# A decoder trunk of two layers: first norm by token tile, first weights in four parts, and other orders of products in four places

## The chip, the cores and the metric

The kernel runs on one core of a Trainium2 chip. What counts is the device time of one execution in microseconds, as the median of several runs. The core's engines are TensorE (PE; PEld is its loading of the stationary operand), VectorE (DVE), ScalarE (ACT), GpSimd (POOL) and SyncE (SP), which issues nearly all DMAs. All arithmetic is in float32.

## The reference

There are 256 tokens of width 1024 and two layers. Each layer does

```
h = rms_norm(x, attn_norm);  x = x + mixing_layer(h)     # dilated and sparse attention, 8 + 8 heads of 64
h = rms_norm(x, ffn_norm);   x = x + hierarchical_moe(h) # 4 groups x 4 experts of 1024 -> 512 -> 1024
gate = sigmoid(rms_norm(x, ple_norm) @ w_ple_gate)
x = x + gate * (p @ w_ple_proj)
```

and a last `rms_norm` follows, where `rms_norm(x, g) = x / sqrt(mean(x*x) + 1e-6) * g`. In `mixing_layer`, `h @ w_in` gives queries, keys and values of all branches; for the compressed branch, blocks of 32 tokens (every 16) of two of the key and value groups go through a two-layer perceptron with gelu, and the queries attend to the 15 compressed keys. In `hierarchical_moe` each token picks the best of 4 groups and in it the best 2 of 4 experts; its output is the sum of these experts' outputs with softmax weights. Every token must take the experts that the logits name, so the routing needs the finished sum of attention and residual.

## The kernel before, in words

Tokens lie in two tiles of 128 (`t` = 0, 1) and the width in 8 blocks of 128 (`k`). `x[:, t, :]` has tokens on partitions. The products want the width on partitions, so a normalised tile is turned by PE (a transpose of 128x128 is a product with the identity, which lies in the table tile `tab`) into PSUM and copied from there with the norm's gain into `hT`.

Weights stream from memory in pieces of up to 2 MB, always in one order: 10 pieces for attention (the first, `P_KCV`, holds the columns for compressed keys, compressed values and two further 128-column groups), 48 for the eight pairs of experts (gate, up and down in two halves each), and 2 for the last gate. They go into a ring of 6 slots and, in the expert stage, 3 more in memory that attention no longer needs. SP issues them in order (`load_piece`, L387); a piece waits until the piece before it in its slot has been used up (`piece_used`, which PE counts up). `arrived(i)` makes PE wait for a piece.

The order of the work on every engine is written out by hand, and engines wait for each other by counting semaphores. PE's order (`pe_layer`) is what sets the sequence:

- **Start (layer 0).** SP issues `x` in one DMA, the tables, the small vectors (`small`, with gains), the first piece, then `cost_parts` and the other pieces. DVE squares tile 0 and ACT tile 1 (L1217, L955), DVE makes the mean of both (L1221), POOL raises it to the power -0.5 (L1151), and both engines scale their tile (L1223, L957). PE turns tile 0, then tile 1 (`turn`, L488); two tokens tiles share a bank, so the copies to `hT` (L963, L1230) wait for the second tile. Then come the products with `P_KCV`: `features` for three blocks of 128 weight columns with 256 tokens as the moving operand (L505), and `tokens` for the fourth block and each token tile (L512).
- **Layer change.** For layer 1, the next norm is done tile by tile while the last gate of layer 0 is still running. PE runs all four blocks for tile 0 (L527, then L512), then turns tile 1 (`turn_next`, L474), waits for its copy into `hT` (DVE L1636, ACT L1143), and runs the four blocks for tile 1.
- **Compressed keys.** After `P_QA` PE turns the perceptron's hidden units (L598), waits for DVE's copy (L1289), does 12 small products (L603, L607), then the value product of token tile 0 with `P_VA`, 8 products of 512 columns (`tokens`, L512).
- **Routing.** PE computes the router's logits (L751, L756), then two of four products with `w_ple_proj` (`embed(0)`, `embed(2)`, two k-steps of 512 columns each, L764) while DVE works out the choices. Then it ranks the tokens of each expert by a product with a triangular matrix (L774, L775) and counts them (L778). DVE makes from the ranks the matrix `pick` (L1467, L1477), which PE needs to gather the tokens of the first pair (`gather`, L785).
- **Last pair of a layer.** In pair 7, PE runs gate and up (L831), then scatters pair 6's output back to the tokens (`scatter`, 4 products of 512 columns, L794), turning the activation (L805) between the third and the fourth. Before the fourth it waits for ACT's copy of the turned activation (L1081), since both use PSUM bank 4. Then it turns the pick matrix (L811) and runs the down product (L870).

Of the kernel before, what the change touches and what calls it, by code (L numbers as in the profile page):

```python
# [14 lines left out]
P = 128  # L15
# [29 lines left out]
RING = 6  # L45
# [5 lines left out]

FIRST_LATE = 4
# [102 lines left out]
class Chain:  # L155
# [10 lines left out]
    def wait(self):  # L166
# [4 lines left out]
    ple_in=16, sq_act=4, sq_dve=2, ms_ready=4, rstd_ready=4, xn_dve=1, xn_act=3,  # L171
    turned=3 * KT // 2, hT_act=3 * KT // 2, hT_dve=3 * KT // 2, kcv_out=1, qb_out=1, kb_out=1, qa_out=1, ka_out=1,
# [11 lines left out]


FIRST = dict(sq_act=1, sq_dve=1, ms_ready=1, rstd_ready=1, xn_dve=1, xn_act=1, turned=KT // 2, hT_act=KT // 2,
             hT_dve=KT // 2)


def build_trunk(nc, x_in, small_in, parts_in, table_in, fgain_in, w_in, w_out, w_ck1, w_cv1,  # L190
# [3 lines left out]
    with ctx:  # L194
# [137 lines left out]
        def sem(name):  # L332
# [5 lines left out]
        x_in_sem, table_sem, fgain_sem, out_sem = sem("x_in"), sem("table"), sem("fgain"), sem("out_s")  # L338
        small_sem = sem("small_in")

        names = """ple_in sq_act sq_dve ms_ready rstd_ready chain_dve xn_dve xn_act turned hT_act hT_dve kcv_out qb_out kb_out qa_out ka_out cmp_out va_out
# [8 lines left out]
            ple_q ple_kept ple_z ple_th ple_x padded fin_half fin_sum fin_rstd fin_x fin_dve fin_act""".split()  # L350
# [4 lines left out]
        def cum(l, name, n):  # L355

            return PER_LAYER[name] * l + n - (FIRST.get(name, 0) if l else 0)
# [71 lines left out]
        def sp_layer(sp, l):  # L429
# [7 lines left out]
            if l < DEPTH - 1:  # L437
                for i in range(RING):
                    if i == RING - 2:

                        sp.wait_ge(s["hT_act"], cum(l, "hT_act", 3 * KT // 2))
                        sp.wait_ge(s["hT_dve"], cum(l, "hT_dve", 3 * KT // 2))
                        sp.wait_ge(s["ple_q"], cum(l, "ple_q", 4))
                        sp.dma_start(small[:], small_in[(l + 1) % DEPTH]).then_inc(small_sem, 16)
# [11 lines left out]
        def pe_layer(pe, l):  # L456
# [24 lines left out]
            def turn(event, src):  # L481


                for t in range(TT):
                    pe.wait_ge(s["xn_act" if t else "xn_dve"], cum(l, "xn_act" if t else "xn_dve", event + 1))
                    for k in range(KT):
                        at = (k % 2) * SEQ + t * P
                        m = nc.tensor.transpose(ps[:, k // 2, at:at + P], src[:, t, k * P:(k + 1) * P], ident)  # L488
                        if t == TT - 1 and k % 2 == 1:
                            m.then_inc(s["turned"], 1)  # L490
# [5 lines left out]

            if l == 0:
                turn(0, xn)
                pe.wait_ge(small_sem, 16 * l + 16)
                turned_in(0)  # L500
# [8 lines left out]
            def tokens(bank, c, w, col, n, t):  # L509

                for k in range(KT):
# [4 lines left out]
            arrived(P_KCV)  # L516
            w = slot8(P_KCV)
            if l == 0:
                features(4, 0, w, 0)
                features(4, SEQ, w, P).then_inc(s["kcv_out"], 1)  # L520
                features(5, 0, w, 2 * P)
                tokens(6, 0, w, 3 * P, P, 0)
                tokens(6, P, w, 3 * P, P, 1).then_inc(piece_used, 1)
            else:
                def tile_features(bank, c, col, t):
                    for k in range(KT):
                        m = mm(ps[:, bank, c + t * P:c + (t + 1) * P], w[:, k, col:col + P],  # L527
                               hT[:, k, t * P:(t + 1) * P], start=(k == 0), stop=(k == KT - 1))
                    return m
# [3 lines left out]
                for t in range(TT):  # L533
                    if t:
                        turn_next(l - 1, 1)
                        pe.wait_ge(s["nx_hT_dve"], cum(l - 1, "nx_hT_dve", 3))
                        pe.wait_ge(s["nx_hT_act"], cum(l - 1, "nx_hT_act", 4))
                    tile_features(4, 0, 0, t)
                    m = tile_features(4, SEQ, P, t)
                    if t:  # L540
                        m.then_inc(s["kcv_out"], 1)
                    tile_features(5, 0, 2 * P, t)
                    m = tokens(6, t * P, w, 3 * P, P, t)
                m.then_inc(piece_used, 1)
# [55 lines left out]
            m.then_inc(s["hid_turned"], 1)  # L600
            pe.wait_ge(s["hidT_ready"], cum(l, "hidT_ready", 1))
# [9 lines left out]
            arrived(P_VA)  # L611
            w = slot8(P_VA)
            pe.wait_ge(s["qb_dve"], cum(l, "qb_dve", 1))
            pe.wait_ge(s["qb_act"], cum(l, "qb_act", 1))
            tokens(0, 0, w, 0, 512, 0).then_inc(s["va_out"], 1)
# [129 lines left out]
            for k in range(KT):  # L745
                if k in (0, KT // 2):
                    n = KT // 2 + (4 if k else 2)
# [12 lines left out]
            def embed(n):  # L760
# [9 lines left out]
            embed(2)  # L770
# [8 lines left out]
            m.then_inc(s["counted"], 1)  # L779

# [16 lines left out]
            pe.wait_ge(s["xn_act"], cum(l, "xn_act", 3))  # L797
# [16 lines left out]
            def pair(j):  # L814
# [981 lines left out]
```

## Time and profile before

| what | value |
|---|---|
| time, median of 3 runs | 846.44 us (846.41 to 848.15) |
| the profiled execution's own time | 848.07 us |
| its span on the core | 846.3 us |
| PE busy in the span | 816.4 us, 96% |
| DVE, ACT, POOL busy | 270.0, 148.4, 18.5 us |
| share of the chain that ended last | PE 92%, DVE 3%, issue 2%, ACT 2%, DMA 1% |
| moved by DMA | 262.10 MB, mean 310 GB/s |

The span runs from the first instruction on the core to the last; the execution's own time also holds what lies around it. The chain of work that ended last is followed backwards from the last instruction, at each step to what released it, or to the instruction ahead of it on its engine. Busy time of PE counts from an instruction's start to a modelled end, so instructions that follow each other closely overlap in it. One float32 product shows as two PE instructions, a transpose as one.

### The profile page before, as it was taken

Reading aid. Unit: us, or ns where it says so; the run is one execution under the profiler, and the core shown is the slowest. Engines: PE = TensorE matmul, PEld = TensorE weight load, DVE = VectorE, ACT = ScalarE, POOL = GpSimd, SP = SyncE. Lnnn points to the kernel's source line nnn. Section 1 sums busy time; section 2 is a strip of 40 time slices with the busy share of each in tenths; the row PEclk is TensorE's granted clock in tenths of the full one; section 3 lists DMA queues with packets and bytes.
Section 4 is the critical chain, followed back from the end, with each engine's and each line's share of the span. In section 5 each row is a group of like instructions: output and inputs, shape, how many; then the busy total and the mean of one; then the engine's idle time right before and its main releaser. Section 6 shows DMA issues by size and latency. Waiting matters only on the chain.

```text
span 846.3 us, 10194 instructions
## 1 busy us (share of the span) xinstructions
PE 816.4 (96%) x4164; PEld 440.2 (52%) x4164; DVE 270.0 (32%) x862; ACT 148.4 (18%) x402; POOL 18.5 (2%) x25
## 2 busy tenths in 40 slices
PE   5999999999999999999999999998999999999996
PEld 4888564444444434434488865544443344434342
DVE  2410592232121233233242118714211222413234
ACT  2010392200001000001211008702000010000111
POOL 0000000000001010000000000000000000100000
PEclk9999999999999999999999999999999999999999
DMA  9985315849999999999535832094999999999901
GB/s 379 385 316 194 133 54 198 329 189 425 426 431 425 427 425 425 430 427 422 210 145 199 351 137 101 1 379 168 372 424 430 428 422 431 424 426 427 415 9 50
DMA packets 21201, 262.10 MB, mean 310 GB/s; under 512 B 3005, under 2 KB 3005, under 8 KB 5536
## 3 DMA queue, kind: packets, MB, share of 16 engines
q1 hardware_dynamic: 18848, 254.72, 72.8%
q10 hardware_dynamic: 1152, 5.24, 1.6%
q0 software_dynamic: 1152, 1.46, 0.5%
q8 instruction: 34, 0.56, 0.3%
q14 instruction: 15, 0.12, 0.0%
HBM read 259.95 MB, written 4.19 MB: 312 GB/s over the span
## 4 chain that ended last, share of the span: by engine, by line
PE 92%; DVE 3%; issue 2%; ACT 2%; DMA 1%; POOL 0%; POOLq 0%; DVEq 0%; ACTq 0%
PE ps L831 26%; PE ps L870 13%; PE ps L505 12%; PE ps L785 7%; PE ps L698 7%; PE ps L512 5%; PE ps L924 5%; PE ps L794 4%; PE ps L651 2%; PE ps L764 2%; PE ps L527 1%; PE ps L677 1%; PE ps L568 1%; PE ps L636 1%; PE ps L805 1%
## 5 line engine op out<-in xcount | busy, mean ns | idle before, releaser
L831 PE MATMUL ps<-ring,work 128*64 128x512 f32 x736 | 160.7, 592 | 0.0
L831 PEld LDWEIGHTS ps<-ring,work 128*64 128x64 f32 x736 | 52.7, 137 | 104.1 <-issue 103.6
L505 PE MATMUL ps<-hT,ring 128*128 128x256 f32 x464 | 102.8, 384 | 1.2 <-DVE hT L1230 1.2
L505 PEld LDWEIGHTS ps<-hT,ring 128*128 128x128 f32 x464 | 88.9, 193 | 14.6 <-issue 2.4
L785 PEld LDWEIGHTS ps<-work,hT 128*128 128x128 f32 x512 | 59.0, 191 | 13.2 <-issue 13.2
L785 PE MATMUL ps<-work,hT 128*128 128x128 f32 x512 | 62.6, 278 | 1.7 <-DVE work L1477 1.7
L870 PE MATMUL ps<-ring,work 128*64 128x512 f32 x288 | 64.0, 596 | 0.0
L698 PE MATMUL ps<-ring,hT 128*128 128x512 f32 x128 | 57.2, 597 | 0.0
L924 PE MATMUL ps<-ring,hT 128*128 128x512 f32 x128 | 55.4, 592 | 0.0
L870 PE MATMUL ps<-work 128*64 128x512 f32 x224 | 49.8, 595 | 0.0
L1017 ACT ACTIVATE work<-work 128x128 f32<-128x128 f32 x96 | 42.8, 449 | 11.7 <-DVE work L1305 11.7
L512 PE MATMUL ps<-ring,hT 128*128 128x128 f32 (+2 forms) x192 | 44.8, 389 | 0.0
L1586 DVE COPY work<-ps 128x512 f32<-128x512 f32 x16 | 11.1, 693 | 99.0 <-PE ps L870 99.0
L924 PEld LDWEIGHTS ps<-ring,hT 128*128 128x128 f32 x128 | 24.2, 190 | 30.1 <-issue 30.1
L1575 DVE TENSOR_TENSOR work<-work,ps 128x512 f32<-128x512 f32 x16 | 11.0, 690 | 88.5 <-PE ps L831 88.5
L870 PEld LDWEIGHTS ps<-ring,work 128*64 128x64 f32 x288 | 19.8, 137 | 36.9 <-issue 36.4
L794 PE MATMUL ps<-work 128*128 128x512 f32 x80 | 36.9, 600 | 1.4 <-ACT work L1081 1.4
L1079 ACT ACTIVATE work<-ps 128x512 f32<-128x512 f32 x16 | 9.6, 598 | 158.6 <-PE ps L831 158.6
L698 PEld LDWEIGHTS ps<-ring,hT 128*128 128x128 f32 x128 | 23.5, 190 | 26.6 <-issue 26.5
L1571 DVE SCALAR_TENSOR_TENSOR work<-work,ps 128x512 f32<-128x512 f32 x16 | 11.0, 690 | 81.2 <-ACT work L1079 81.2
L1081 ACT ACTIVATE work<-ps 128x512 f32<-128x512 f32 x16 | 9.6, 598 | 151.2 <-PE ps L805 151.2
L831 PE MATMUL ps<-costs,work 128*64 128x512 f32 x160 | 36.0, 592 | 0.0
(208 smaller groups left out, 747.3 us busy)
## 6 DMA issues: line engine op xcount, KB each, us to landing
ring<-w_expert_up_dram SPq DMA_DIRECT2D x24, 2048.0 KB, 22.7
ring<-w_expert_gate_dram SPq DMA_DIRECT2D x22, 2048.0 KB, 19.7
ring<-w_expert_down_dram SPq DMA_DIRECT2D x18, 2048.0 KB, 28.5
work<-w_expert_down_dram SPq DMA_DIRECT2D x14, 2048.0 KB, 22.3
ring<-w_in_dram SPq DMA_DIRECT2D x10, 2048.0 KB, 11.8
costs<-w_expert_gate_dram SPq DMA_DIRECT2D x6, 2048.0 KB, 25.8
ring<-w_out_dram SPq DMA_DIRECT2D x4, 2048.0 KB, 8.7
work<-w_expert_gate_dram SPq DMA_DIRECT2D x4, 2048.0 KB, 19.4
```

Source lines behind the costliest of these rows:

```text
L505: m = mm(ps[:, bank, c:c + SEQ], w[:, k, col:col + P], hT[:, k, :], start=(k == 0), stop=(k == KT - 1))
L512: m = mm(ps[:, bank, c:c + n], hT[:, k, t * P:(t + 1) * P], w[:, k, col:col + n], start=(k == 0), stop=(k == KT - 1))
L651: m = nc.tensor.transpose(ps[:, 2 + j % 2, c:c + P], pr[:, j % BUF_W, c:c + P], ident)
L698: m = mm(ps[:, 4 + 2 * t + half, :], hT[:, k, t * P:(t + 1) * P], slot8(P_WO0 + half)[:, k, :], start=(k == 0), stop=(k == KT - 1))
L764: m = mm(ps[:, PLE_BANKS[n], :], pT[:, k, t * P:(t + 1) * P], ple_w[:, k, half * 512:(half + 1) * 512], start=(k == 0), stop=(k == 1))
L785: m = mm(ps[:, 2 + k // 4, (k % 4) * P:(k % 4 + 1) * P], rows[:, t, k * P:(k + 1) * P], pick[:, t, :], start=(t == 0), stop=(t == 1))
L794: mm(ps[:, SCATTER_BANKS[n], :], pickT[:, t, :], y[:, half * 512:(half + 1) * 512], start=True, stop=True).then_inc(s["scattered"], 1)
L831: m = mm(ps[a * CAP:(a + 1) * CAP, b, :], xg[:, k, a * CAP:(a + 1) * CAP], w2[:, a, kp, :], start=(k == 0), stop=(k == KT - 1))
L870: m = mm(ps[a * CAP:(a + 1) * CAP, 5 + half, :], actT[:, f, a * CAP:(a + 1) * CAP], w2[:, a, f, :], start=(f == 0), stop=(f == FT - 1))
L924: m = mm(ps[:, n, :], hT[:, k, t * P:(t + 1) * P], w[:, k, :], start=(k == 0), stop=(k == KT - 1))
L1017: A(pr[:, j % BUF_W, c:c + n], cost[:, j % BUF_S, c:c + n], ACT.Exp, scale=-1.0, bias=low[:, j, t:t + 1], accum_out=den[:, j, t:t + 1]).th ...
L1586: V.tensor_copy(y[:, 512:1024], ps[:, 6, :]).then_inc(s["y_dve"], 1)
```

## The change

Five things are changed; what is computed stays the same.

1. In layer 0 the norm is done by token tile. `x` comes in two DMAs, with the tables between them; each engine takes half the width of each tile (ACT the first 512, DVE the rest): square tile 0, square tile 1, then scale tile 0, scale tile 1. POOL's power is taken for each tile by itself. PE turns ten times the identity into an unused bank when the tables are in (`WARM`), then tile 0 into two banks of its own; DVE copies one bank in one instruction, ACT the other in four.
2. The first piece's columns lie in memory as four blocks of 128 one behind the other, in both layers. In layer 0 SP loads the four blocks in four DMAs with a semaphore each, and `cost_parts` after them.
3. Both layers now use the same order for this piece: blocks 0, 1, 2 for tile 0, the transposes of tile 1, block 3 for tile 0, then four blocks for tile 1. Layer 0's products so have 128 moving columns, as layer 1's had.
4. The first two k-steps of the value product run before the wait for the hidden units' copy; in the last pair the activation is turned after the second scatter; the second k-step of `embed(2)` runs after ranking and counting.
5. Semaphore counts follow; the first norm has semaphores of its own.

```diff
+            def turn_first(t):
+
+                pe.wait_ge(s["st_xn_act"], t + 1)
+                pe.wait_ge(s["st_xn_dve"], t + 1)
+                for k in range(KT):
+                    m = nc.tensor.transpose(ps[:, 2 * t + k // 4, (k % 4) * P:(k % 4 + 1) * P],
+                                            xn[:, t, k * P:(k + 1) * P], ident)
+                    if k % 4 == 3:
+                        m.then_inc(s["st_turned"], 1)
...
+            w4 = home(l, P_KCV).rearrange("p (b k n) -> p b k n", b=4, k=KT)
+
+            def kcv_block(t, b):
+
+                if l == 0 and t == 0:
+                    if b < 3:
+                        pe.wait_ge(kcv_in[b], 16)
+                    else:
+                        arrived(P_KCV)
+                cols = slice(t * P, (t + 1) * P)
+                bank, c = ((4, 0), (4, SEQ), (5, 0), (6, 0))[b]
+                for k in range(KT):
+                    wk, hk = w4[:, b, k, :], hT[:, k, cols]
+                    m = mm(ps[:, bank, c + t * P:c + (t + 1) * P], *((wk, hk) if b < 3 else (hk, wk)),
+                           start=(k == 0), stop=(k == KT - 1))
+                return m
+
             if l == 0:
+                for i in range(WARM):
+                    nc.tensor.transpose(ps[:, 7, (i % 4) * P:(i % 4 + 1) * P], ident, ident)
+                turn_first(0)
+                pe.wait_ge(s["st_hT_dve"], 1)
+                pe.wait_ge(s["st_hT_act"], 4)
             else:
+                arrived(P_KCV)
                 pe.wait_ge(s["nx_hT_dve"], cum(l - 1, "nx_hT_dve", 2))
                 pe.wait_ge(s["ple_x"], cum(l - 1, "ple_x", 3))
+            for b in range(3):
+                kcv_block(0, b)
+            if l == 0:
+                turn_first(1)
+            else:
+                turn_next(l - 1, 1)
+            kcv_block(0, 3)
+            if l == 0:
+                pe.wait_ge(s["st_hT_dve"], 2)
+                pe.wait_ge(s["st_hT_act"], 8)
+            else:
+                pe.wait_ge(s["nx_hT_dve"], cum(l - 1, "nx_hT_dve", 3))
+                pe.wait_ge(s["nx_hT_act"], cum(l - 1, "nx_hT_act", 4))
+            kcv_block(1, 0)
+            kcv_block(1, 1).then_inc(s["kcv_out"], 1)
+            kcv_block(1, 2)
+            kcv_block(1, 3).then_inc(piece_used, 1)
...
+            arrived(P_VA)
+            w = slot8(P_VA)
+            pe.wait_ge(s["qb_dve"], cum(l, "qb_dve", 1))
+            pe.wait_ge(s["qb_act"], cum(l, "qb_act", 1))
+            tokens(0, 0, w, 0, 512, 0, 0, 2)
...
-            tokens(0, 0, w, 0, 512, 0).then_inc(s["va_out"], 1)
+            tokens(0, 0, w, 0, 512, 0, 2).then_inc(s["va_out"], 1)
...
+            def embed(n, parts=(0, 1)):
                 t, half = n // 2, n % 2
-                for k in range(2):
+                for k in parts:
                     m = mm(ps[:, PLE_BANKS[n], :], pT[:, k, t * P:(t + 1) * P],
                            ple_w[:, k, half * 512:(half + 1) * 512], start=(k == 0), stop=(k == 1))
-                m.then_inc(s["ple_q"], 1)
+                    if k == 1:
+                        m.then_inc(s["ple_q"], 1)
             pe.wait_ge(s["ple_in"], cum(l, "ple_in", 16))
             embed(0)
-            embed(2)
+            embed(2, (0,))
...
+            embed(2, (1,))
...
                             pe.wait_ge(s["xg_ready"], cum(l, "xg_ready", 2 * j + 2 + n))
+                        if n == 2 and last:
+                            turn_activation(j)
                         if n == 3:
-                            if last:
-                                turn_activation(j)
                             pe.wait_ge(s["actT_ready"], cum(l, "actT_ready", j + 1))
...
+            def first_norm():
+                for t in range(TT):
+                    act.wait_ge(x_in_sem[t], 16)
+                    A(xn[:, t, 0:512], x[:, t, 0:512], ACT.Square, scale=D ** -0.5, accum_out=nsq[:, t:t + 1]
+                      ).then_inc(s["st_sq_act"], 1)
+                for t in range(TT):
+                    act.wait_ge(s["st_rstd"], t + 1)
+                    A(xn[:, t, 0:512], x[:, t, 0:512], ACT.Copy, scale=nrstd[:, t:t + 1]).then_inc(s["st_xn_act"], 1)
+                    if t == 0:
+                        act.wait_ge(small_sem, 16)
+                for t in range(TT):
+                    act.wait_ge(s["st_turned"], 2 * t + 2)
+                    for k in range(KT // 2, KT):
+                        A(hT[:, k, t * P:(t + 1) * P], ps[:, 2 * t + 1, (k - 4) * P:(k - 3) * P], ACT.Copy,
+                          scale=gain(0, k)).then_inc(s["st_hT_act"], 1)
...
-                inverse_rms(0)
+                for t in range(TT):
+                    pool.wait_ge(s["st_ms"], t + 1)
+                    nc.gpsimd.tensor_tensor(nrstd[:, t:t + 1], nsq[:, 2 + t:3 + t], tab[:, C_POW:C_POW + 1], ALU.pow
+                                            ).then_inc(s["st_rstd"], 1)
...
+            def first_norm():
+                for t in range(TT):
+                    part = nx[:, 6 + t:7 + t]
+                    dve.wait_ge(x_in_sem[t], 16)
+                    V.tensor_tensor_reduce(xn[:, t, 512:D], x[:, t, 512:D], x[:, t, 512:D], 1.0 / D, 0.0, ALU.mult,
+                                           ALU.add, part).then_inc(s["st_sq_dve"], 1)
+                    dve.wait_ge(s["st_sq_dve"], t + 1)
+                    dve.wait_ge(s["st_sq_act"], t + 1)
+                    V.tensor_scalar(nsq[:, 2 + t:3 + t], part, nsq[:, t:t + 1], EPS, ALU.add, ALU.add
+                                    ).then_inc(s["st_ms"], 1)
+                for t in range(TT):
+                    dve.wait_ge(s["st_rstd"], t + 1)
+                    V.tensor_scalar(xn[:, t, 512:D], x[:, t, 512:D], nrstd[:, t:t + 1], None, ALU.mult
+                                    ).then_inc(s["st_xn_dve"], 1)
+                dve.wait_ge(small_sem, 16)
+                for t in range(TT):
+                    dve.wait_ge(s["st_turned"], 2 * t + 1)
+                    V.tensor_tensor(hT[:, 0:4, t * P:(t + 1) * P],
+                                    ps[:, 2 * t, :].rearrange("p (k n) -> p k n", k=4),
+                                    gain(0, 0, 4).unsqueeze(2).to_broadcast([P, 4, P]), ALU.mult
+                                    ).then_inc(s["st_hT_dve"], 1)
...
-                sp.dma_start(x[:], x_in.rearrange("(t p) d -> p t d", p=P)).then_inc(x_in_sem, 16)
+                sp.dma_start(x[:, 0, :], x_in[0:P, :]).then_inc(x_in_sem[0], 16)
                 sp.dma_start(tab[:], table_in).then_inc(table_sem, 16)
+                sp.dma_start(x[:, 1, :], x_in[P:2 * P, :]).then_inc(x_in_sem[1], 16)
                 sp.dma_start(small[:], small_in[0]).then_inc(small_sem, 16)
-                for i in range(RING):
+                kcv, kcv_src = home(0, P_KCV), piece_src(0, P_KCV)
+                for b in range(4):
+                    part = slice(b * KT * P, (b + 1) * KT * P)
+                    sp.dma_start(kcv[:, part], kcv_src[:, part]
+                                 ).then_inc(kcv_in[b] if b < 3 else slot_in[SLOT_OF[0][P_KCV]], 16)
+                sp.dma_start(parts, parts_in).then_inc(parts_sem, 16)
+                for i in range(1, RING):
                     load_piece(sp, 0, i)
-                    if i == 0:
-                        sp.dma_start(parts, parts_in).then_inc(parts_sem, 16)
...
-            (QA, 512), (KA, 512), (VA, 512), (QB, 512), (KC, 512), (KW, N_IN - KW))], axis=2),
+            (QA, 512), (KA, 512), (VA, 512), (QB, 512), (KC, P), (KC + P, P), (KC + 2 * P, P), (KC + 3 * P, P),
+            (KW, N_IN - KW))], axis=2),
```

`WARM = 10`, `TT = 2`, `KT = 8`, `P = 128`. In ACT and DVE the functions `norm` are gone, and `first_norm` is called in their place in layer 0.

## Rows read from the trace of the kernel before

**Rows 1.** The page: PE busy us (share) x instructions; DMA busy tenths of 40 slices.

```profile
PE 816.4 (96%) x4164; PEld 440.2 (52%) x4164; DVE 270.0 (32%) x862; ACT 148.4 (18%) x402; POOL 18.5 (2%) x25
...
DMA  9985315849999999999535832094999999999901
```

**Rows 2.** Waits of PE, whole span: waited for, us in total, times, longest us.

```profile
PE ps L488 <- DVE xn L1223: 9.1, 1, 9.1
PE ps L785 <- DVE work L1477: 1.7, 2, 0.9
...
PE ps L603 <- DVE work L1289: 1.4, 2, 0.7
PE ps L527 <- ACT hT L1143: 1.4, 1, 1.4
PE ps L794 <- ACT work L1081: 1.4, 2, 0.7
```

**Rows 3.** Timeline of 0 to 45: start us, us, engine, operation, tiles, count, idle before.

```profile
5.80 1.22 DVE L1217 CUSTOM_DVE_ANT_0 xn<-x 128x1024 f32<-128x1024 f32 x1 [3.88 <-DMA x<-x_rows_dram]
...
8.15 0.75 DVE L1223 TENSOR_SCALAR xn<-x,stat 128x1024 f32<-128x1024 f32 x1 [0.91 <-POOL stat L1151]
...
9.05 3.65 PE L488 MATMUL ps<-tab,xn 128*128 128x128 f32 x16 [9.05 <-DVE xn L1223]
...
13.92 12.17 PE L505 MATMUL ps<-hT,ring 128*128 128x256 f32 x48 [1.22 <-DVE hT L1230]
...
29.50 15.71 PE L505 MATMUL ps<-hT,ring 128*128 128x256 f32 x72
```

**Rows 4.** Windows: stretch, its us, busy us of each engine, granted clock, DMA share, GB/s.

```profile
9.00:14.00 5.00, 3.72 (x17) 3.38 (x17) 1.66 (x4) 1.93 (x5) 0.00 (x0) 1.00 1.04 436
600.00:785.00 185.00, 185.00 (x954) 80.86 (x952) 47.85 (x108) 14.11 (x25) 4.55 (x4) 1.00 1.01 427
```

**Rows 5.** PE by form, 14 to 16.9 and 18 to 25: count, busy us, mean ns.

```profile
L505 PE MATMUL ps<-hT,ring 128*128 128x256 f32 x7 | 3.3, 653 | 1.2 <-DVE hT L1230 1.2
...
L505 PE MATMUL ps<-hT,ring 128*128 128x256 f32 x34 | 7.5, 379 | 0.0
```

**Rows 6.** Timeline of the layer change, 429 to 436.

```profile
429.79 1.14 DVE L1672 TENSOR_SCALAR xn<-x,stat 128x512 f32<-128x512 f32 x1 [0.66 <-POOL stat L1184]
...
431.17 1.95 PE L512 MATMUL ps<-ring,hT 128*128 128x128 f32 x16
...
432.95 1.04 PE L474 MATMUL ps<-tab,xn 128*128 128x128 f32 x8
...
435.38 0.80 PE L527 MATMUL ps<-hT,ring 128*128 128x128 f32 x5 [1.38 <-ACT hT L1143]
```

**Rows 7.** Timeline of PE after the compressed keys, 82 to 92.

```profile
84.36 7.13 PE L512 MATMUL ps<-ring,hT 128*128 128x512 f32 x16
```

**Rows 8.** Timeline of layer 0's last pair, 375 to 382.

```profile
376.47 2.84 PE L794 MATMUL ps<-work 128*128 128x512 f32 x6
...
379.79 0.60 ACT L1081 ACTIVATE work<-ps 128x512 f32<-128x512 f32 x1 [9.47 <-PE ps L805]
...
380.44 1.13 PE L794 MATMUL ps<-work 128*128 128x512 f32 x2 [0.69 <-ACT work L1081]
```

**Rows 9.** Timeline of layer 0's routing, 166 to 173.

```profile
167.63 3.68 PE L764 MATMUL ps<-work,small 128*128 128x512 f32 x8
...
170.53 0.26 DVE L1451 SCALAR_TENSOR_TENSOR work<-work 128x16 f32<-128x16 f32 x2
...
171.77 0.19 DVE L1467 SCALAR_TENSOR_TENSOR work<-ps,work 128x32 f32<-128x32 f32 x1 [0.23 <-PE ps L775]
```

**Rows 10.** Layer 1's last pair: issue, KB and us to landing, PE's use.

```profile
750.90 0.33 SPq L387 DMA_DIRECT2D ring<-w_expert_up_dram  x1
...
ring<-w_expert_up_dram SPq DMA_DIRECT2D x1, 2048.0 KB, 34.6
...
779.32 10.47 PE L831 MATMUL ps<-ring,work 128*64 128x512 f32 x48
```

More of the change, by code:

```diff
@@ L49 @@
 PIECES = ATT_PIECES + PAIRS * PAIR_PIECES + 2
+WARM = 10
 FIRST_LATE = 4
@@ L337, in build_trunk @@
         parts_sem = sem("cost_parts")
-        x_in_sem, table_sem, fgain_sem, out_sem = sem("x_in"), sem("table"), sem("fgain"), sem("out_s")
+        x_in_sem = [sem(f"x_in{t}") for t in range(TT)]
+        kcv_in = [sem(f"kcv_in{b}") for b in range(3)]
+        table_sem, fgain_sem, out_sem = sem("table"), sem("fgain"), sem("out_s")
         small_sem = sem("small_in")
-        names = """ple_in sq_act sq_dve ms_ready rstd_ready chain_dve xn_dve xn_act turned hT_act hT_dve kcv_out qb_out kb_out qa_out ka_out cmp_out va_out
+        names = """ple_in sq_act sq_dve ms_ready rstd_ready chain_dve xn_act turned hT_act hT_dve kcv_out qb_out kb_out qa_out ka_out cmp_out va_out
             blk_ready kb_act vs_ready vw_ready gate_act gate_dve qb_dve qb_act gelu_x gelu_t gelu_done
@@ L355, in cum @@
         def cum(l, name, n):
-            return PER_LAYER[name] * l + n - (FIRST.get(name, 0) if l else 0)
+            return PER_LAYER[name] * l + n
         def piece_src(l, i):
@@ L479, in arrived @@
                 pe.wait_ge(slot_in[SLOT_OF[l][i]], 16 * (len(earlier(l, i)) + 1))
[L481 to L490, printed above, removed]
+            def turn_first(t):
[6 more added lines that the diff above has]
+                        m.then_inc(s["st_turned"], 1)
             def turned_in(event):
@@ L507, in features, with tokens @@
                 return m
-            def tokens(bank, c, w, col, n, t):
-                for k in range(KT):
+            def tokens(bank, c, w, col, n, t, k0=0, k1=KT):
+                for k in range(k0, k1):
                     m = mm(ps[:, bank, c:c + n], hT[:, k, t * P:(t + 1) * P], w[:, k, col:col + n],
@@ L514, in tokens @@
                 return m
-            arrived(P_KCV)
-            w = slot8(P_KCV)
-            if l == 0:
[L519 to L523, printed above, removed]
-            else:
[L525 to L529, printed above, removed]
+            w4 = home(l, P_KCV).rearrange("p (b k n) -> p b k n", b=4, k=KT)
@@ L746, in pe_layer @@
                 if k in (0, KT // 2):
-                    n = KT // 2 + (4 if k else 2)
+                    n = 4 if k else 2
                     pe.wait_ge(s["hT_act"], cum(l, "hT_act", n))
@@ L931, in pe_layer @@
             embed(3)
-            turned_in(2)
+            turned_in(1)
             arrived(P_PG)
@@ L972, in act_layer @@
             if l == 0:
-                norm(0)
-                act.wait_ge(small_sem, 16)
-                evac_turned(0, 0)
+                first_norm()
             used(act, l, P_KCV)
@@ L1233, in dve_layer @@
             if l == 0:
-                dve.wait_ge(x_in_sem, 16)
-                norm(0)
-                dve.wait_ge(small_sem, 16)
-                evac_turned(0, 0)
+                first_norm()
             dve.wait_ge(s["kcv_out"], cum(l, "kcv_out", 1))
```

73 lines of the change are left out of this document (18 added, 55 removed).

## The prediction

> **What bounds the kernel now.** I read the table of engines first: TensorE (PE) is busy for 816.4 of 846.3 us [rows 1], so the end is set by the length of PE's own sequence plus the holes in it, and everything else matters only where it makes a hole. The waits of PE say where the holes are [rows 2]: 9.1 us before the first transpose, 1.4 us at the layer change (L527), twice 0.7 us before the compressed keys (L603), twice 0.7 us before the last scatter (L794), 1.7 us in two pieces before the gathers (L785). No DMA is among them. The timeline of the first 30 us shows the start step by step [rows 3], short windows show rates there and in the second expert stage [rows 4, 5], and the timelines around each other hole show what would have been ready to run in it [rows 6 to 9]. Last I looked at how near the weight stream comes to being late [rows 10].
>
> A hole in the waits is counted from the modelled end of the instruction ahead. A matmul instruction is issued every 0.11 us (128 columns: 16 in 1.95 us less the tail, [rows 6]) or 0.43 us (512 columns: 16 in 7.13 us less the tail, [rows 7]) while its record is longer, so what closing a hole returns is the distance of starts less the issue time, a little over the wait. One fp32 product is two instructions; a transpose is one.
>
> **Part 1, the start.** Before: both token tiles arrive in one DMA and ScalarE and VectorE start on them at 5.8; the squares end at 7.0, the mean, POOL's power and the scaling at 8.9; 16 transposes run from 9.05; the first product starts at 13.92 and the work on the first weight piece ends at 29.50 [rows 3]. After, the queue order is tile 0, the tables, tile 1, the small vectors, then the piece in four parts. At 436 GB/s [rows 4] 0.52 MB takes 1.2 us. Counted back from 5.7 for 1.05 MB: tile 0 at 4.5, tables (0.39 MB) 5.4, tile 1 at 6.6, small (0.57 MB) 7.9, parts at 9.1, 10.3, 11.5 and 12.7.
> - VectorE's program squares both tiles before it scales the first, and ScalarE's likewise, so tile 0's scaled rows wait for tile 1's arrival at 6.6. From there: half a row squared 0.7 (half of 1.22 and a fixed part), the sum 0.2, half a row scaled 0.45 (half of 0.75 and a fixed part), 0.3 between them: 8.2. POOL's power for tile 0 starts when the tables are in, at 5.5 or so, and is done within the 1.1 us that lie between squares and scaling before: hidden. Its second one overlaps VectorE's scaling, and L1672 took 1.14 us for half a row beside a POOL memset where L1223 took 0.75 for a whole one [rows 3, 6]; VectorE starts first here, so I add nothing, at most 0.6.
> - The ten added transposes of the identity start with the tables at 5.4 and take 10 x 0.22 (16 in 3.65 us) = 2.2: done at 7.6, before 8.3. Hidden by the wait for the norm.
> - Eight transposes from 8.3: 1.7 plus a tail of 0.2, to 10.2. The evacuation has the same form as at the layer change (VectorE one 128x512, ScalarE four of 128), and there PE waited 1.38 us after its last transpose [rows 6]. First product: 11.6, against 13.92. All parts of the weights but the last have landed by then, and part four is wanted only after three blocks.
> - From there eight blocks of 8 products of 128 columns, 16 x 0.111 = 1.78 each, 14.3; tile 1's eight transposes now lie inside this, 0.9 at the pace of L474 [rows 6]; their evacuation (1.4) lies under the fourth block (1.8). Sum 15.2 at full pace, ending at 26.8 plus what the clock costs.
> - The clock. The windows print a granted clock of 1.00 throughout [rows 4], but the first products run at 653 ns a record and those from 18 us at 379 [rows 5]; issue distances are half to double, so PE is at its 1.2 GHz level at 14 us and at 2.4 GHz later. 15.58 us (13.92 to 29.50) hold 13.9 us of work at full pace (24 x 0.43 + 16 x 0.223): 1.6 lost. The 16 transposes ahead (3.65 us, then 1.2 us of nothing) ran at the low pace and did not end it. I take 1.6 again; bounds 0 (clock up when the products start) and 3.2 (twice as long at the low level, since products of 128 columns have not been seen to raise it).
>
> The piece is then done at 11.6 + 15.2 + 1.6 = 28.4, against 29.50: 1.1, with bounds -0.5 and 3.5 (no low pace in products, and transposes at 0.11 instead of 0.21). SP's queue moves the same bytes in the same order but for the tables between the tiles; four more issues at 0.33 each [rows 10] push the later pieces' issues back 1.3, far ahead of their turn in the stream. VectorE gets the compressed keys' input later relative to the end of the piece (two blocks, 3.6, instead of 7), but its 8 adds and 16 cost tables have the 14 us of the next piece to hide in.
>
> The rule weighed here: the Trainium skill, "TensorE: Matmul & The Clock Gate", Part 4: PE-mode transpose, says that transposes do not count as busy time for the gate in the way products do. By that the ten extra transposes buy nothing, and the sum stays as it is; without it the total below would be 8.8 instead of 6.4.
>
> **Part 2, the layer change.** Now tile 0's four blocks run, then tile 1's transposes (432.95), then 1.38 us of nothing, and the next product at 435.38 [rows 6]. The last transpose is issued at about 433.73, so the next could be at 433.84: 1.54 us. After, the transposes run where L512 starts (431.17), and its 1.78 us lie under the evacuation. ScalarE and VectorE have tile 1's scaled rows at 429.79 + 1.14 = 430.93; with 0.1 for the semaphore that is just in time for weights loaded at 431.06. Gain 1.5; bounds 0.9 (rows 0.6 late) and 1.6. In this part nothing is added.
>
> **Part 3, the compressed keys.** After hid's transposes PE waited 0.72 us for their copy; then two k-steps of the value product, independent of it, 4 x 0.43 = 1.72 [rows 2, 7]. They now run first. Weights and bank were ready long before. Compressed keys come 0.9 later relative to the old place of the wait, but 5 us of the same product still stand before their reader. 0.8 twice: 1.6; bounds 1.4 and 1.7.
>
> **Part 4, the last scatter.** Six instructions (three scatters, 0.43 each) from 376.47, the four transposes from 379.1, ScalarE's copy from 379.79 for 0.60, the last scatter at 380.44 [rows 8]. With one scatter (0.86) moved behind the transposes these run at 378.29, the copy ends at 379.53, the third scatter at 379.59: the last starts 0.85 earlier. Its input for the transposes comes from VectorE ahead of the first scatter's addition, so it isn't late. Twice, 1.7; bounds 1.2 and 1.8.
>
> **Part 5, routing.** Eight instructions fill PE from 167.63 to 171.1; two of them (0.86) move behind the ranking. The ranking's input is done at 170.53 + 0.26 = 170.8 [rows 9], so it can start at 170.9 instead of 171.15. But VectorE is free for the answer only at 171.77 - 0.23 = 171.54: it starts at 171.58, not 171.77. So only 0.2 of the 0.9 us hole goes, and the rest stays VectorE's chain. Twice, 0.4; bounds -0.2 and 0.6. The kept copies on ScalarE come 1.4 later, with the whole of the first pair's gate product ahead of their reader.
>
> **Sum.** 1.1 + 1.5 + 1.6 + 1.7 + 0.4 = 6.3, with the parts' rounding 6.4. The profiled execution has 848.07 us, 1.8 outside its span, 1.6 above the median shown; from its own time this gives 841.7. I take the same difference from the median: 846.4 - 6.4 = **840.0 us**.
>
> **Rivals.**
> - The clock is up when the first product starts: start 3.5 instead of 1.1, total 8.8, 837.6. For: 18 transposes now stand ahead with less between them. Against: 16 in a row did not do it.
> - The weight stream eats it. From 600 to 785 the DMA share is full at 427 GB/s [rows 4], and a piece of the last pair, issued at 750.90, lands 34.6 later at 785.5, while the last third of the 10.47 us that starts at 779.32 needs it at 786: under 1 us to spare [rows 10]. If the stream stood fixed in time, only 0.8 of all that comes before plus the last 0.85 would be kept: 844.8. Against: issue follows release, and the page's DMA row dips to 4 in the slices ahead of both expert stages (slices 9 and 28) [rows 1], so the stream starts when PE starts on it and moves with it.
> - The layer change gives nothing since tile 1's rows come late in the new place (1.14 us beside the memset), and routing nothing: 6.4 - 1.9, 841.9.
> - The other side: narrow products do not raise the clock. All eight blocks at the low pace (0.213 against 0.111) cost 8 x 16 x 0.10 = 13 and the transposes 0.9, instead of 1.6: 12.3 more, 852.3. It decides from 6.4 us of added loss, that is about 13 us longer at 1.2 GHz. Against: narrow products fill PE as fully as wide ones.
>
> **How the numbers follow.** Forecast 0.58, early clock 0.18, late layer change 0.08, weight stream 0.09, low clock 0.04; 0.03 for anything else without change. Range 837.4 to 842.6: it holds the first three and the terms' bounds (start 3.5 and -0.5). A measurement tells 0.2%, 1.7 us, from no change: faster 0.92, within 0.04, slower 0.04.
>
> **What would show it.** First product near 11.6, the next piece's first near 28.4, the low pace in some 16 records; no PE wait at the layer change and before the compressed keys; none above 0.1 before the last scatter; a hole at the gathers of 0.1 or so, and a new one of 0.6 before the ranking. Wrong would be a PE wait on a DMA, a first product after 13, or full pace at the first block.

## The result, and the profile after

The changed kernel takes 843.22 us (median of 6, 842.58 to 844.45); the kernel before, run beside it, 846.45 (846.41 to 848.49). The ratio of the runs is 0.9957, with an interval of 0.9946 to 0.9968. Between the two medians lie 3.2 us, which is half of the 6.4 forecast, and the time lies 0.6 us outside the range given. The profiled execution took 843.76 us, 841.7 of it in the span.

The page's row of busy times answers to [rows 1]:

```profile
PE 819.3 (97%) x4222; PEld 443.3 (53%) x4222; DVE 270.3 (32%) x864; ACT 149.7 (18%) x409; POOL 19.1 (2%) x26
```

PE is busy 2.9 us longer than before, 2.4 of it the ten added transposes, and the span is 4.6 shorter: the holes have shrunk. The waits of PE (line and releaser: us in total, times, longest) answer to [rows 2]:

```profile
PE ps L528 <- DMA tab<-tables_dram: 5.6, 1, 5.6
...
PE ps L522 <- issue: 1.3, 1, 1.3
PE ps L485 <- DVE xn L1248: 1.1, 1, 1.1
...
PE ps L784 <- DVE work L1481: 0.8, 2, 0.4
```

The holes at the layer change, before the compressed keys, before the last scatter and before the gathers are gone from the list; a new one of 0.4 stands before the ranking (L784), where 0.6 was foreseen. The only wait of PE on a DMA is the one for the tables at the start, so the weight stream has moved along with PE and that rival is out.

The timeline of the four places in the middle (start us, us, engine, line, operation, tiles, count, idle before) answers to [rows 6 to 9]:

```profile
83.01 0.33 PE L606 MATMUL ps<-tab,work 64*128 64x64 f32 x2
83.27 1.98 PE L505 MATMUL ps<-ring,hT 128*128 128x512 f32 x4
85.18 0.42 PE L616 MATMUL ps<-work,small 128*64 128x32 f32 x4
...
170.84 0.41 PE L784 MATMUL ps<-work,tab 128*128 128x32 f32 x2 [0.40 <-DVE work L1481]
...
378.08 0.60 PE L816 MATMUL ps<-tab,work 128*128 128x128 f32 x4
378.52 1.98 PE L805 MATMUL ps<-work 128*128 128x512 f32 x4
...
430.09 1.04 PE L473 MATMUL ps<-tab,xn 128*128 128x128 f32 x8
430.98 1.95 PE L522 MATMUL ps<-ring,hT 128*128 128x128 f32 x16
432.76 1.50 PE L522 MATMUL ps<-hT,ring 128*128 128x128 f32 x12
```

At the layer change the product of block 3 (430.98) now covers the copies, and the next block starts at 432.76 with no idle time; the last scatters follow the turned activation without a wait; the value product (83.27) fills the place where PE waited for the hidden units.

The start is the place that did not go as forecast. Its timeline, to be read against [rows 3]:

```profile
5.59 2.40 PE L528 MATMUL ps<-tab 128*128 128x128 f32 x10 [5.59 <-DMA tab<-tables_dram]
...
7.55 0.69 DVE L1240 CUSTOM_DVE_ANT_0 xn<-x 128x512 f32<-128x512 f32 x1 [1.81 <-DMA x<-x_rows_dram]
...
9.13 1.94 PE L485 MATMUL ps<-tab,xn 128*128 128x128 f32 x8 [1.14 <-DVE xn L1248]
...
12.35 8.11 PE L522 MATMUL ps<-hT,ring 128*128 128x128 f32 x48 [1.28 <-issue]
20.29 1.04 PE L485 MATMUL ps<-tab,xn 128*128 128x128 f32 x8
21.16 1.95 PE L522 MATMUL ps<-ring,hT 128*128 128x128 f32 x16
22.95 5.52 PE L522 MATMUL ps<-hT,ring 128*128 128x128 f32 x48
28.31 1.95 PE L522 MATMUL ps<-ring,hT 128*128 128x128 f32 x16
30.10 15.27 PE L498 MATMUL ps<-hT,ring 128*128 128x256 f32 x70
```

VectorE squares tile 1 only at 7.55, the first product comes at 12.35, and its group of 48 takes 8.11 us where the same form takes 5.52 at 22.95. The next piece begins at 30.10, which is 0.6 later than before (29.50). The windows of this stretch (stretch, its us; busy us and instructions of PE, PEld, DVE, ACT, POOL; granted clock, DMA share, GB/s) give the pace:

```profile
12.40:17.50 5.10, 5.10 (x24) 5.10 (x25) 0.00 (x0) 0.00 (x0) 0.00 (x0) 1.00 1.06 447
17.70:22.00 4.30, 4.30 (x41) 4.30 (x40) 0.69 (x1) 0.64 (x3) 0.00 (x0) 1.00 1.01 427
```

24 instructions in 5.10 us are 0.21 us each, 41 in 4.30 are 0.105: PE is at 1.2 GHz for the first 5 us of products and at 2.4 GHz after that. The granted clock prints 1.00 in both, as in [rows 4]; here too the issue distance has to be read instead. The first record of the clock in this trace is its rise, at 17.61 us, and ahead of the first record the windows print 1.00. The times of a rise or fall given below are those of such records.

### The profile page after: what moved, and what is told of

It reads as the page before. It is cut to its first block, busy times and chain, and to the rows that moved or that the text cites. A ratio compares the mean times of both kernels' runs of the same rounds, so it can differ in the third digit from the quotient of the medians.

```text
span 841.7 us, 10326 instructions
## 1 busy us (share of the span) xinstructions
PE 819.3 (97%) x4222; PEld 443.3 (53%) x4222; DVE 270.3 (32%) x864; ACT 149.7 (18%) x409; POOL 19.1 (2%) x26
## 4 chain that ended last, share of the span: by engine, by line
PE 92%; DVE 2%; issue 2%; ACT 2%; DMA 1%; POOLq 0%; POOL 0%; SPq 0%; DVEq 0%; ACTq 0%
PE ps L842 26%; PE ps L881 13%; PE ps L498 11%; PE ps L796 7%; PE ps L707 7%; PE ps L935 5%; PE ps L505 4%; PE ps L805 4%; PE ps L522 4%; PE ps L660 2%; PE ps L686 1%; PE ps L773 1%; PE ps L576 1%; PE ps L645 1%; PE ps L816 1%
## 5 line engine op out<-in xcount | busy, mean ns | idle before, releaser
L498 PE MATMUL ps<-hT,ring 128*128 128x256 f32 x416 | 90.7, 380 | 0.0
L498 PEld LDWEIGHTS ps<-hT,ring 128*128 128x128 f32 x416 | 78.7, 190 | 11.4 <-issue 0.8
L505 PE MATMUL ps<-ring,hT 128*128 128x512 f32 (+1 forms) x128 | 37.7, 447 | 0.0
```

What stands on the lines that cost most here:

```text
L498: m = mm(ps[:, bank, c:c + SEQ], w[:, k, col:col + P], hT[:, k, :], start=(k == 0), stop=(k == KT - 1))
```

## The experiments

Theory A: the four changed orders give what the sum says, and what is missing was lost at the start, where the clock decides how fast the first products run. Theory B: the start gives its 1.1 us, and a gain elsewhere is given back, to the weight stream above all.

**e1_before** (no edit), **e2_rest** (only the four orders; the start as before) and **e3_start** (only the start) ran side by side. The core of e2's edit at the layer change, in the kernel before:

```diff
                     if t:
-                        turn_next(l - 1, 1)
                         pe.wait_ge(s["nx_hT_dve"], cum(l - 1, "nx_hT_dve", 3))
...
                     tile_features(5, 0, 2 * P, t)
+                    if not t:
+                        turn_next(l - 1, 1)
                     m = tokens(6, t * P, w, 3 * P, P, t)
```

and of e3's, in the changed kernel, with the other three orders put back likewise:

```diff
             if l == 0:
                 turn_first(1)
-            else:
-                turn_next(l - 1, 1)
             kcv_block(0, 3)
+            if l:
+                turn_next(l - 1, 1)
```

> The kernel before once more, unchanged, for a second profile beside the first. Theory A (the clock at the start): times of this kernel lie either at 846.4 or about 1.7 us higher, since the first products in some executions run at the low pace and in others not; in an execution of about 846.4 the first products stand 0.21 us apart from the start and the next piece begins near 27.9 instead of 29.5 us, with all later distances as in the first profile. Theory B (the weight stream): the first 30 us are the same in every execution, and the 1.7 us lie in a wait of TensorE for a weight piece in an expert stage.

> The start as in the kernel before; only the four changed orders: transposes at the layer change one block earlier, two k-steps ahead of the compressed keys, the activation turned before the third scatter, half of the embedding product behind the ranking. Theory A: these give what the two profiles show between 30 us and the end, 5.1 us, so 841.3, less than the changed kernel's 843.2, and the start takes back the difference. Theory B: the weight stream keeps part of it, 842.6 or more, with a TensorE wait for a weight piece in the profile.

> Only the changed start (norm by tile, four parts, ten warm-up transposes, narrow products); the other orders as before (at the layer change tile 1 is turned after all four blocks again). Theory A: slower than before by about 1.9 us in the median (848.3), and its times spread over some 2 us, as the length of the low pace among the first products changes from execution to execution. Theory B: slower by the 0.6 us that the two profiles show, 847.0, with little spread.

The times of the kernel before fall into two groups. Of the 12 executions of e1, six took 846.45 to 846.53 us and six 848.0 to 848.73. Over the whole study, 36 of 68 executions of it lie between 846.41 and 846.81, 32 between 847.98 and 848.80, and none in between; the median of a few falls into one group or the other by chance. The profile on which the prediction rests (848.07) is of the upper group.

e2_rest took 841.62 us (ratio 0.9932, 0.9919 to 0.9946), which is faster than the whole change; it has two groups as well (four executions at 841.49 to 841.63, two at 843.36 and 843.83; in the profile, which is of the 843.83 one, the first 48 take 12.88 us and the clock rises at 18.48). Lower group against lower group the four orders give 4.9 (846.5 to 841.6). e3_start took 848.04 us (847.5 to 848.7; ratio 1.0009, 1.0000 to 1.0018): against the lower group of before it costs 1.5 us, against the upper (848.4 in the middle) it returns 0.4. The two add up: 846.5 - 4.9 + 1.5 = 843.1, where 843.22 was measured. Theory B falls, and the changed start is a loss against the lower group.

**e10_warm0**: the changed kernel without the ten transposes of the identity.

```diff
-WARM = 10
+WARM = 0
```

> The changed kernel without its ten warm-up transposes; all else as changed. If ten transposes with breaks of 1.1 and 1.3 us after them rarely bring the clock up before the first product, the time stays at 843.2 and its spread at 2 us. If they do shorten the low pace, it rises by up to 1.5 us, to 844.7.

843.52 us (842.59 to 844.36; ratio 0.9959, 0.9946 to 0.9973), as the changed kernel with them. The ten as they stand do nothing that can be measured. In the changed kernel's profile they end at 7.99, and PE then has 1.14 us without work, eight transposes, and 1.28 us without work.

**e4_prodwarm**: in their place 16 real products, of zeros that lie in memory from 2 us on.

```diff
-WARM = 10
+WARM = 16
...
-                    nc.tensor.transpose(ps[:, 7, (i % 4) * P:(i % 4 + 1) * P], ident, ident)
+                    mm(ps[:, 7, (i % 4) * P:(i % 4 + 1) * P], zeros[:, 0:P], zeros[:, 0:P], start=True, stop=True)
+                pe.wait_ge(table_sem, 16)
```

> The changed kernel with one edit: in place of ten transposes of the identity, which wait for the tables, sixteen fp32 products of 128 columns with zeros, which start when VectorE has cleared the padding, near 2 us. They write a bank that is not in use. Theory A: the clock is up when tile 0 is turned, its transposes stand 0.11 apart, the first product comes 0.8 us earlier, near 11.5, and none runs at the low pace: 3.3 us less than the changed kernel's profile, a median near 840.2 and times within 0.5 us of each other. Theory B, or zeros not raising the clock: 843.2 as before this edit.

840.69 us (840.3 to 842.86; ratio 0.9923, 0.9909 to 0.9938). PE's timeline:

```profile
1.98 5.81 PE L530 MATMUL ps<-pc 128*128 128x128 f32 x32 [1.98 <-DVE vbd L1765]
8.77 1.06 PE L485 MATMUL ps<-tab,xn 128*128 128x128 f32 x8 [0.97 <-DVE xn L1251]
11.11 5.60 PE L522 MATMUL ps<-hT,ring 128*128 128x128 f32 x48 [1.28 <-ACT hT L978]
```

The group of 48 takes 5.60 us instead of 8.11, and the eight transposes 1.06 instead of 1.94. With the clock up the next piece begins at 26.35 instead of 30.10. This is the early clock that the prediction gave as a rival, reached by another means. The times were expected within 0.5 us of each other, but two of the six executions took 841.74 and 842.86. Their mean granted clock is 0.995, against 0.997 in the four others; e6 below has a profile with such a clock.

**e5_rest_prodwarm**: the same 16 products put before the old start, with the four orders.

> The four changed orders with the start of the kernel before (one DMA for both tiles, the whole first piece, wide products), and ahead of its transposes the sixteen products with zeros. Theory A: the clock is up before 9 us, the 16 transposes end near 10.9, the first product waits for the piece's landing, near 13.1, and the next piece begins near 27.0: 0.9 us below the lower level of the run with the four orders alone, that is 840.7, without the upper level near 843.6. Theory B: two levels as without the products, 841.6 and 843.6.

842.42 us (840.71 to 842.5; ratio 0.9937, 0.9923 to 0.9951). One group of times was expected and two came: two executions at 840.71 and 840.92, three at 842.42 to 842.5. In the profile, of the 840.71 one, PE is without work for 1.74 us between these products and the transposes and for 2.12 before the first product, where it waits for the first piece:

```profile
8.96 1.94 PE L488 MATMUL ps<-tab,xn 128*128 128x128 f32 x16 [1.74 <-DVE xn L1232]
13.03 10.60 PE L510 MATMUL ps<-hT,ring 128*128 128x256 f32 x48 [2.12 <-DMA ring<-w_in_dram]
```

In the three others the clock probably fell back in one of these breaks: their mean granted clock is 0.995, where the two at 840.71 and 840.92 have 0.997, and e6 below has a profile at 0.995 with a fall in it. No trace of these three themselves is there to show it.

**e7_turnwarm16**: the changed kernel with 16 instead of 10 transposes of the identity.

```diff
-WARM = 10
+WARM = 16
```

> The changed kernel with 16 warm-up transposes instead of 10, so that PE turns without a break from 5.6 to 10.8. If transposes count toward the clock as products do (products of zeros from 2.0 brought it up at 6.15), it is up before the first product near 12.3 and the time falls to about 840.7. If they do not: the clock rises only some us after the first product, and the time stays at 843.2, spread over 2 us.

840.81 us (840.18 to 841.15; ratio 0.9922, 0.9906 to 0.9937), in four executions within 1.0 us of each other:

```profile
5.09 3.68 PE L528 MATMUL ps<-tab 128*128 128x128 f32 x16 [5.09 <-DMA tab<-tables_dram]
9.19 1.08 PE L485 MATMUL ps<-tab,xn 128*128 128x128 f32 x8 [0.43 <-DVE xn L1248]
11.55 5.59 PE L522 MATMUL ps<-hT,ring 128*128 128x128 f32 x48 [1.28 <-ACT hT L975]
```

Nothing but transposes runs ahead of L485, and its eight run at the high pace already (1.08 against 1.94). The trace has the clock's rise at 8.99. So transposes do raise the clock. The Trainium skill, "TensorE: Matmul & The Clock Gate", Part 4: PE-mode transpose, says that they do not count as PE-busy in the same way; this trace does not agree, and the measurement decides.

**e11_before_turnwarm**: the kernel before with 11 such transposes directly ahead of its 16, which tests whether its two groups are the clock's. **e8_before** is one more profile of the kernel before, to catch the lower group.

```diff
+                for i in range(11):
+                    nc.tensor.transpose(ps[:, 7, (i % 4) * P:(i % 4 + 1) * P], ident, ident)
```

> The kernel before with eleven transposes of the identity ahead of its own sixteen, so that TensorE turns without a break from the tables' landing at 6.6 to the end of them. Theory A (the two levels of the kernel before are the clock's, which its 16 transposes raise before the first product in some executions and not in others): all executions at the lower level or under it, 845.6 to 846.5, none near 848, and in the profile the clock is up before the first product. Theory B: two levels as before.

> The kernel before unchanged, one profile more. Theory A: if its time is near 846.5, the first products run at the high pace and the next piece begins near 27.9 us; if it is near 848.2, as in the two profiles so far, near 29.5. Theory B: near 29.5 either way.

All 11 executions took 845.66 to 846.65 us, median 846.34; of the 15 of the kernel before beside them eight lay at 847.98 to 848.67 (ratio 0.9985, 0.9976 to 0.9994). The upper group is gone:

```profile
6.91 2.61 PE L499 MATMUL ps<-tab 128*128 128x128 f32 x11 [6.91 <-DMA tab<-tables_dram]
9.31 3.15 PE L488 MATMUL ps<-tab,xn 128*128 128x128 f32 x16
14.06 10.60 PE L507 MATMUL ps<-hT,ring 128*128 128x256 f32 x48 [1.60 <-DVE hT L1232]
```

The 48 take 10.60 us against 12.17 in [rows 3], though the first starts 0.14 later. e8 fell into the upper group again (848.15), with the first product at 13.75 at the low pace. No trace of the unchanged kernel's lower group was had: that its clock is up when the products start follows from e11 and is not seen directly.

**e6_inter_prodwarm**: 13 products of zeros, and each engine squares and scales tile 0 before it squares tile 1.

```diff
                       ).then_inc(s["st_sq_act"], 1)
-                for t in range(TT):
                     act.wait_ge(s["st_rstd"], t + 1)
...
                     V.tensor_scalar(nsq[:, 2 + t:3 + t], part, nsq[:, t:t + 1], EPS, ALU.add, ALU.add
                                     ).then_inc(s["st_ms"], 1)
-                for t in range(TT):
                     dve.wait_ge(s["st_rstd"], t + 1)
```

> The changed kernel with products of zeros (13) instead of transposes ahead, and the first norm's order changed: each engine squares and scales tile 0 before it touches tile 1. If tile 1's landing is what holds up tile 0 (the reading of the first product at 12.35 instead of 11.6): transposes of tile 0 near 7.4, the copies then wait for the small vectors (landing near 8.9), first product near 10.3, the next piece near 25.6 instead of 26.35, median near 839.9. If not: 840.7 as with the products alone.

841.45 us (839.31 to 841.8; ratio 0.9922, 0.9908 to 0.9937). Tile 0 is turned at 6.99, but its copies are queued behind tile 1's norm, so the first product comes at 11.00, not at 10.3, after 2.94 us without work, and the clock falls again at 11.94. PE's timeline, from an execution of 841.44 us:

```profile
6.99 1.07 PE L485 MATMUL ps<-tab,xn 128*128 128x128 f32 x8 [0.36 <-ACT xn L971]
11.00 7.22 PE L522 MATMUL ps<-hT,ring 128*128 128x128 f32 x48 [2.94 <-ACT hT L976]
```

and its windows (columns as above):

```profile
12.00:15.30 3.30, 3.30 (x18) 3.30 (x17) 0.00 (x0) 0.00 (x0) 0.00 (x0) 0.50 1.09 453
15.40:18.00 2.60, 2.60 (x25) 2.60 (x25) 0.00 (x0) 0.00 (x0) 0.00 (x0) 1.00 1.00 429
```

Here the granted clock is printed as it is, 0.50 and then 1.00, and the count of instructions agrees in the main: 18 in 3.30 us, then 25 in 2.60 (those that cross an edge of a window count in it).

The six executions fall into two groups. The four at 841.44 to 841.8 have a mean granted clock of 0.995 or 0.996, this profile's among them; the two at 839.31 and 840.0 have 0.997. So in e4, e5 and e6 every execution of the upper group shows the lower clock, and none of the lower group does. The two groups of the kernel before cannot be told apart in this way: what lies ahead of the first record counts as 1.00, and both groups have 0.997 or 0.998 (e1).

**e9_filled**: the break is filled. On top of e6, tile 0's copies go ahead of tile 1's scaling, and 8 more products of zeros stand behind its transposes.

```diff
                 turn_first(0)
+                for i in range(8):
+                    mm(ps[:, 7, (i % 4) * P:(i % 4 + 1) * P], zeros[:, 0:P], zeros[:, 0:P], start=True, stop=True)
...
+                act.wait_ge(small_sem, 16)
+                evac_tile(0)
+                scale_tile(1)
+                evac_tile(1)
```

> The changed kernel with three further edits in the start: 13 products of zeros from 2 us on; tile 0 squared and scaled before tile 1 is touched, and copied to hT before tile 1 is scaled; and 8 more products of zeros after tile 0's transposes, so that TensorE has no break of over 1 us before the first real product. Theory A (the clock falls back in a break after early work): no fall in the profile, first product near 10.4 when the first weight part lands, the next piece near 25.6, times within 0.6 us of each other near 839.5. If breaks do not matter: two levels, near 839.5 and 841.6, as in the run with the order of the norm alone.

839.22 us (838.68 to 839.89; ratio 0.9906, 0.9890 to 0.9921): the best of all, better than both kernels. Its timeline:

```profile
1.98 5.14 PE L530 MATMUL ps<-pc 128*128 128x128 f32 x26 [1.98 <-DVE vbd L1780]
7.25 1.07 PE L485 MATMUL ps<-tab,xn 128*128 128x128 f32 x8
8.16 1.95 PE L534 MATMUL ps<-pc 128*128 128x128 f32 x16
10.93 5.60 PE L522 MATMUL ps<-hT,ring 128*128 128x128 f32 x48 [0.82 <-DMA ring<-w_in_dram]
```

The clock rises at 6.14 and stays up through the start, and all four executions show 0.997. The first product is 0.5 later than expected since now the first part of the weights ends the wait (0.82 us). The copies ahead of it waited for the small vectors until 9.53, so arrivals bound this start and no longer the norm. The two quicker executions of e6 lie within 0.2 us of e9's range: what e9 removes is e6's slower group.

## Why the prediction was half right

Each term, as the two profiles give it (distance between the same two places of PE's sequence on either side of a hole):

| term | forecast gain | measured |
|---|---|---|
| start (begin of the second piece) | 1.1 | -0.60 |
| layer change | 1.5 | 1.62 |
| compressed keys, two layers | 1.6 | 0.60 + 0.59 |
| last scatter, two layers | 1.7 | 0.86 + 0.87 |
| routing, two layers | 0.4 | 0.18 + 0.34 |

**The four orders held.** Their measured terms sum to 5.1 (e2 gives 4.9) against 5.2. The layer change, the last scatter and the routing came at their size. The compressed keys were taken too large by 0.2 a layer: between the first instruction of L505 and the small products lie 1.91 us (83.27 to 85.18) where four issues of 0.43 are 1.72, so the change from one product to another cost PE some 0.2 here that the working did not charge (VectorE's copy was done by 84.00 and did not hold it up). The rivals "weight stream" and "late layer change" are out by the traces, and so is the low clock throughout: products of 128 columns reach the high pace.

**Part 1 failed, in two of its terms.** It took the first product at 11.6 and the low pace at 1.6 us; they measured 12.35 and 2.6.
- *Tile 1's arrival.* "Tile 1 at 6.6" was worked out from the rate of 436 GB/s; VectorE got it at 7.55. The rest of that chain then takes 0.2 less than forecast, and the first product is at 12.35 instead of 11.6: 0.75. Tile 0 and the tables came nearly on time (4.66 and 5.59 against 4.5 and 5.4). Between 4.5 and 7.5 us the trace has a mean of 334 GB/s, where [rows 4] gave 436 for 9 to 14 and the kernel before moved 466 in the same stretch. So the rate was the mis-sized term; why it is lower there was not tested. It also differs between executions: in the six other profiles with `x` in two DMAs, tile 1's squares start at 6.86 (e10) to 8.14 (e9), all of them after 6.6.
- *The clock.* "The 16 transposes ran at the low pace and did not end it" took one execution for a rule. Transposes raise the clock (e7, e11), and by e11 and the two groups before's unbroken 16 seem to do so in time in about half its executions. The change breaks that run into 10 and 8 with 1.14 us between, and has 1.28 us more before the first product; in the profiles of that start, with the ten (after, e3) and without them (e10), the first products run at the low pace. The forecast took 1.6 us of loss, or 3.2 us of products at half pace; 5.2 (12.35 to 17.6) cost 2.6, so this is 1.0. None of the signs that the prediction named as wrong was seen, apart from the wait for the tables that it had foreseen; what did not fit was the low pace, in some 25 instructions instead of 16.

The split itself did save time. With the clock up in both, the next piece begins at 26.79 in e7 and at 28.06 in e11, 1.3 us earlier with the changed start, and at 26.35 in e4 against 27.04 in e5. So by these profiles it was the clock, and not the split, that made the start a loss.

**The base failed as well.** "I take the same difference from the median" was wrong: the profiled execution of before paid the low clock; the median, by e11, did not. In its own profile the changed kernel is 4.3 us better than before in its (848.07 to 843.76), against 6.4: the 2.1 missing are the start's 1.7, the keys' 0.4, 0.2 that lie outside the span (1.8 before, 2.0 after) and 0.1 that the forecast's sum was rounded up by, less 0.3 that the other terms gave more. The other 1.1 of the 3.2 is the base: before's profile lay 1.6 above its median, the changed kernel's 0.5.

What the prediction lacked was in its rows: a profiled execution 1.6 us above a median whose three runs spanned 846.41 to 848.15, and 1.6 us of low pace at the start in that very execution. The two numbers belonged together.

## What to carry to other kernels

Hold the profiled execution's own time against the spread of the runs before subtracting from a median: where the runs fall into two groups, a cost seen in the profile may be one that the median does not pay. Work put ahead of the first products to raise the clock has to last until it rises, and a break behind it can lose the clock again. Ten transposes, with a break of 1.14 us behind them, gave nothing (e10); sixteen, with one of 0.43, gave 2.4 us (e7). Whether their number or the shorter break decides was not tested. The e4 profile kept the clock over breaks of 0.97 and 1.28 us, but two of its six executions seem to have lost it. Filling the breaks, with tile 0 moved ahead, gave most (e9: 4.0 us under the changed kernel's median). When a stage is split by tile so that it starts earlier, follow the first tile's whole chain, copies too: the split pays in full only where none of its steps is queued behind the second tile's (e9 against e4).

## What was not expected of the hardware

- Transposes alone raise TensorE's clock: 16 of 128x128 in float32 from 5.09, the rise at 8.99, and the first products after that at the high pace (e7).
- Products of zeros do it as well: from 1.98 us on, the rise at 6.15 (e4).
- Once up, the clock fell at 11.94 after PE had been without work for 2.94 us up to 11.00, and rose again at 15.35 (e6); after shorter breaks (0.97 and 1.28) it stayed in e4's profile, after 1.74 and 2.12 in e5's; other executions of both have the lower mean clock (0.995) that e6's has with its fall.
- Executions of one program can lie in two groups some 2 us apart (36 and 32 of 68), and a longer unbroken run of transposes ahead of the products removes the upper one (e11).
